# A hybrid GLA, convolution and expert step: segment 2 streamed earlier, half of segment 3 given to VectorE

### What does this kernel compute?

```python
mod = (cond @ w_mod + b_mod)[:, None, :]
sh1, sc1, g1, sh2, sc2, g2 = jnp.split(mod, 6, axis=-1)
m, s_f, s_b = _mixer(x * (1 + sc1) + sh1, s0_f, s0_b, *mixer_w)   # w_in, GLA, conv, w_out
x = _layernorm(DEEPNORM_ALPHA * x + g1 * m, ln1_g, ln1_b)
f = _moe(x * (1 + sc2) + sh2, *moe_w)
x = _layernorm(DEEPNORM_ALPHA * x + g2 * f, ln2_g, ln2_b)
...
# in _mixer: a depthwise convolution of 31 taps over 128 tokens, 1024 channels
u = pw[..., :CONV_W] * jax.nn.sigmoid(pw[..., CONV_W:])
u = lax.conv_general_dilated(u, w_dw[:, None, :], ...) + b_dw
```

### Which lines change?

A function `segment_units(p, u)` now says which segment units follow wide unit u of pass p. Segment 2's 16 units come in pass 1 (one or two behind each wide unit) and the first half of pass 2. Segment 3's K tiles 8 to 15 are VectorE's and come in the second half of pass 2 and the first of pass 3; tiles 0 to 7 stay with TensorE in pass 3. VectorE makes the eight new products between the convolution's operations, every twelfth from 48 to 132, in `segacc`, and TensorE adds that sum to bank 7 behind unit 1 of pass 4. The first of them overwrites segment 2's total in `segacc`. Segment 2's sum over partitions moves from behind unit 4 of pass 3 to behind unit 6 of pass 2 (bank 0 in place of 4), and VectorE takes it in after 36 convolution operations, not after 180. In the GLA part only segment 4's units remain between the small matmuls.

```diff
-SUM_BANK = 4
+SUM_BANK = 0
...
+SEG3_PE = 8
+
+
+def segment_units(p, u):
+    if p == 1:
+        return [(2, kt) for kt in ((3 * u) // 2, (3 * u) // 2 + 1)[:1 + u % 2]]
+    if p == 2:
+        return [(2, 12 + u)] if u < 4 else [(3, SEG3_PE + u - 4)]
+    if p == 3:
+        return [(3, u)] + ([(3, SEG3_PE + 4 + u)] if u < 4 else [])
+    return []
...
             for p in range(1, PASSES_IN):
-                wide_pass(win2, PASS_COL[p], seg=(None, 2, 2, 3, None)[p], kt0=8 * ((p - 1) % 2))
-            segment(3, range(8, KT))
+                wide_pass(win2, PASS_COL[p], p=p)
             segment(4)
...
-            pool.wait_ge(g1_ps, 1)
+            pool.wait_ge(seg3_sum, 1)
             nc.gpsimd.memset(attnT, 0.0).then_inc(s_zero, 1)
...
-            act.wait_ge(used, pass_end(3) + 1)
+            act.wait_ge(seg3_sum, 1)
             nc.scalar.copy(segrow, ps[7][:, :]).then_inc(seg_out, 1)
...
-                    if p == 4 and k == 2:
+                    if p == 3 and k == 2:
                         pe.wait_ge(g1_add, 1)
...
-                    if p == 3:
-                        seg_units(7, [u], end=8)
-                    elif p < 3:
-                        skip_unit()
-                    if p == 3 and u == 4:
+                    for s, kt in segment_units(p, u):
+                        if s == 3 and kt < SEG3_PE:
+                            seg_units(7, [kt], end=KT)
+                        else:
+                            skip_unit()
+                    if p == 4 and u == 1:
+                        pe.wait_ge(g1_acc, G * (2 * SEG_UNITS - SEG3_PE))
+                        for g in range(G):
+                            for q in range(NQ):
+                                last = mm(ps[7][seg_slice(q), :], rt[:, g, :], segacc[:, g, q * BANK:(q + 1) * BANK],
+                                          start=False, stop=(g == 1))
+                        last.then_inc(seg3_sum, 1)
+                    if p == 2 and u == 6:
+                        pe.wait_ge(uT_ev, 3)
                         pe.wait_ge(g1_acc, G * SEG_UNITS)
...
             conv_transposed(0)
-            seg_units(0, range(8, 12), first=8)
+            seg_units(0, range(0, 2))
             conv_transposed(1)
-            seg_units(0, range(12, 16), first=8)
+            seg_units(0, range(2, 4))
             conv_transposed(2)
             scores(0, 1)
             conv_transposed(3)
-            pe.wait_ge(seg_dve, 1)
-            seg_units(0, range(0, 2))
+            seg_units(0, range(4, 5))
             outputs(0, 1)
-            seg_units(0, range(2, 5))
+            seg_units(0, range(5, 8))
             decays(1, 0)
-            seg_units(0, range(5, 12))
+            seg_units(0, range(8, 12))
...
                 for g in range(G):
-                    if kt == 0:
+                    if kt == (SEG3_PE if s == 3 else 0):
                         last = v.tensor_scalar(acc[:, g, :], w, condT[:, kt, g:g + 1], None, ALU.mult)
...
-            for kt in range(8):
-                seg_product(kt)
+            for kt in range(11):
+                seg_product(2, kt)
...
-            seg_product(8)
-            seg_product(9)
+            for kt in range(11, 14):
+                seg_product(2, kt)
...
-                        if done % 6 == 0 and done <= 36:
-                            seg_product(9 + done // 6)
-                        if done == 180:
+                        if done in (6, 12):
+                            seg_product(2, 13 + done // 6)
+                        if done % 12 == 0 and 48 <= done <= 132:
+                            seg_product(3, SEG3_PE - 4 + done // 12)
+                        if done == 36:
                             dve.wait_ge(s_bmod, 32)
                             dve.wait_ge(g1_ps, 1)
                             v.tensor_tensor(modrow[:, 0, :], ps[SUM_BANK][:, :], modrow[:, 0, :], ALU.add).then_inc(g1_add, 1)
...
-                if gi == 0:
-                    dve.wait_ge(seg_add, 1)
-                    segment_in(3, 0, pass_end(4) + 8)
```

More of the change, by code:

```diff
@@ L64 @@
 SEG5_DVE = 8
-PE_UNITS = PRE_UNITS - SEG_UNITS - SEG5_DVE
+SEG3_PE = 8
[7 more added lines that the diff above has]
+    return []
+PE_UNITS = PRE_UNITS - SEG_UNITS - SEG5_DVE - (SEG_UNITS - SEG3_PE)
 MAX_EXTRA = G * P * 2 // (CAP + 1)
@@ L216, in hybrid_step @@
             "h1_prompt", "h1_sample")]
-        seg_out, seg_add, seg_dve = [sem(n) for n in ("seg_out", "seg_added", "seg_evacuated")]
+        seg_out, seg_add, seg_dve, seg3_sum = [sem(n) for n in ("seg_out", "seg_added", "seg_evacuated", "seg3_sum_ps")]
         g1_acc, g1_ps, g1_add, col_one = [sem(n) for n in ("g1_products", "g1_sum_ps", "g1_added", "one_columns")]
@@ L300, in segment @@
                     unit(ring[:, n % SLOTS, :], wmod2[kt * P:(kt + 1) * P, s * D:(s + 1) * D],
-                         s == 2 or s == 5 and kt < SEG5_DVE)
+                         s == 2 or s == 3 and kt >= SEG3_PE or s == 5 and kt < SEG5_DVE)
             def first_mod(qb):
@@ L309, in first_mod, with wide_pass @@
                              .rearrange("(i p) n -> p i n", i=4))
-            def wide_pass(w, col, us=range(PASS_UNITS), seg=None, kt0=0):
+            def wide_pass(w, col, us=range(PASS_UNITS), seg=None, p=0):
                 for i, u in enumerate(us):
@@ L314, in wide_pass @@
                          w[u * 256:(u + 1) * 256, col:col + 1024].rearrange("(i p) n -> p i n", i=2))
+                    for s, kt in segment_units(p, u):
+                        segment(s, [kt])
                     if seg is not None:
-                        segment(seg, [kt0 + i])
+                        segment(seg, [i])
             first_mod(0)
@@ L566, in _ @@
             act.dma_start(lnb, ln1_b[0].partition_broadcast(P)).then_inc(s_lnb, 16)
-            act.wait_ge(seg_dve, 3)
+            act.wait_ge(seg_dve, 2)
             keep(3, g2_row)
@@ L779, in after @@
                 def after(u):
-                    s = 2 + (p - 1) // 2
                     if u == 0 and p == 3:
                         pe.wait_ge(tap_rdy, 2)
-                    if p == 3:
-                        seg_units(7, [u], end=8)
-                    elif p < 3:
-                        skip_unit()
-                    if p == 3 and u == 4:
+                    for s, kt in segment_units(p, u):
+                        if s == 3 and kt < SEG3_PE:
[11 more added lines that the diff above has]
+                        pe.wait_ge(uT_ev, 3)
                         pe.wait_ge(g1_acc, G * SEG_UNITS)
@@ L956, in _ @@
                         pe.wait_ge(m_ev, 4)
-                        pe.wait_ge(g1_acc, G * (SEG_UNITS + SEG5_DVE))
+                        pe.wait_ge(g1_acc, G * (2 * SEG_UNITS - SEG3_PE + SEG5_DVE))
                         for h in range(G):
@@ L1090, in _ @@
             gather_half(0, 1)
-            pe.wait_ge(seg_dve, 3)
+            pe.wait_ge(seg_dve, 2)
             pe.wait_ge(places_rdy, 1)
@@ L1160, in _, with seg_product @@
             made = 0
-            def seg_product(kt, first=2 * SEG_UNITS + PASS_UNITS, acc=segacc):
+            places_of = {}
+            at = 2 * SEG_UNITS + PASS_UNITS
+            for p in range(1, PASSES_IN):
+                for u in range(PASS_UNITS):
+                    at += 1
+                    for key in segment_units(p, u):
+                        places_of[key] = at
+                        at += 1
+            for kt in range(SEG5_DVE):
+                places_of[5, kt] = PRE_UNITS - (SEG_UNITS - SEG5_DVE) - 2 * PASS_UNITS - SEG5_DVE + 2 * kt + 1
+            def seg_product(s, kt, acc=segacc):
                 nonlocal made
-                unit = first + 2 * kt + 1
+                unit = places_of[s, kt]
                 dve.wait_ge(slot[unit % SLOTS], 16 * (unit // SLOTS + 1))
@@ L1289, in _ @@
             gla(1, 0)
-            segment_in(4, 0, pass_end(4) + 8 + SEG_UNITS)
+            segment_in(4, 0, pass_end(4) + SEG_UNITS)
             for i in range(4):
@@ L1299, in _ @@
             dve.wait_ge(s_ln, 64)
-            dve.wait_ge(seg_dve, 2)
+            dve.wait_ge(seg_dve, 1)
             dve.wait_ge(seg_add, 1)
@@ L1306, in _ @@
             for kt in range(SEG5_DVE):
-                seg_product(kt, PRE_UNITS - (SEG_UNITS - SEG5_DVE) - 2 * PASS_UNITS - SEG5_DVE, seg5acc)
+                seg_product(5, kt, seg5acc)
             dve.wait_ge(g1_in, 32)
```

### What did one profiled run look like?

The page is one execution under the profiler, slowest core; times in us unless marked ns, Lnnn a source line. Parts: engine busy times, 40 slices in busy tenths (PEclk is TensorE's granted clock), DMA queues, the critical chain, the costliest instruction groups (busy, mean ns, idle before and its releaser), DMA issues.

```text
span 1635.3 us, 16927 instructions
## 1 busy us (share of the span) xinstructions
PE 1388.4 (85%) x6688; PEld 615.2 (38%) x6689; DVE 549.2 (34%) x927; ACT 126.7 (8%) x198; POOL 73.9 (5%) x22
## 2 busy tenths in 40 slices
PE   4989999998999977598787788997999786899963
PEld 2334444344444454342232133243453331444421
DVE  2104479962365255113221221231113211202315
ACT  0001200202310010000000000000000000000000
POOL 1000000440000006000000000000000000000000
PEclk7899999999999988799887889998999877999977
DMA  9996877653999389999999999999977999996993
GB/s 371 390 398 212 305 286 293 243 206 114 383 372 415 125 344 402 419 424 423 423 424 423 425 423 424 424 423 424 424 321 290 424 424 423 423 424 229 394 423 158
DMA packets 107139, 584.43 MB, mean 357 GB/s; under 512 B 13811, under 2 KB 16075, under 8 KB 47836
## 3 DMA queue, kind: packets, MB, share of 16 engines
q1 hardware_dynamic: 96640, 562.07, 85.5%
q10 hardware_dynamic: 10460, 21.85, 3.5%
HBM read 580.67 MB, written 3.21 MB: 357 GB/s over the span
## 4 chain that ended last, share of the span: by engine, by line
PE 57%; DMA 33%; DVE 3%; issue 3%; SPq 1%; POOL 1%; ACT 0%; DVEq 0%; ACTq 0%; POOLq 0%
PE bank L705 21%; DMA late<-in_w_e_down_dram 16%; PE bank L1012 12%; PE bank L1025 7%; DMA ring<-in_w_e_gate_dram 7%; DMA late<-in_w_e_up_dram 5%; PE bank L948 3%; PE bank L989 3%; DMA ring<-in_w_e_up_dram 3%; PE bank L644 2%; DMA ring<-in_w_in_dram 2%; PE bank L1052 1%; SPq L295 1%; DMA ring<-in_w_mod_dram 1%; PE bank L1086 1%
## 5 line engine op out<-in xcount | busy, mean ns | idle before, releaser
L1012 PE MATMUL bank<-ring,work 128*32 128x512 f32 (+2 forms) x1536 | 313.6, 686 | 90.6 <-DMA ring<-in_w_e_up_dram 36.8
L705 PE MATMUL bank<-ring,hT 128*128 128x512 f32 x768 | 339.7, 602 | 8.0 <-DMA ring<-in_w_in_dram 4.7
L705 PEld LDWEIGHTS bank<-ring,hT 128*128 128x128 f32 x768 | 147.0, 193 | 197.4 <-issue 193.4
L1012 PEld LDWEIGHTS bank<-ring,work 128*32 128x32 f32 (+2 forms) x1536 | 83.4, 130 | 303.8 <-issue 160.9
L989 PE MATMUL bank<-work,arena 128*128 128x128 f32 x1088 | 136.8, 287 | 4.4 <-DVE work L1452 4.4
L989 PEld LDWEIGHTS bank<-work,arena 128*128 128x128 f32 x1088 | 132.0, 202 | 21.1 <-issue 14.9
L1207 DVE SCALAR_TENSOR_TENSOR arena<-work,late,arena 128x256 f32<-128x256 f32 x240 | 95.9, 476 | 0.0
L1025 PE MATMUL bank<-ring,work 128*32 128x512 f32 (+2 forms) x512 | 89.1, 595 | 0.0
L1172 DVE SCALAR_TENSOR_TENSOR work<-ring,late,work 128x2048 f32<-128x2048 f32 x30 | 70.0, 2379 | 29.6 <-DMA ring<-in_w_mod_dram 29.6
L1499 DVE COPY work<-bank 128x512 f32<-128x512 f32 x11 | 7.6, 692 | 196.5 <-PE bank L1012 196.5
L1464 DVE COPY work<-bank 128x512 f32<-128x512 f32 x68 | 47.0, 691 | 78.7 <-PE bank L989 78.7
(11 more groups left out here) (248 smaller groups left out, 897.0 us busy)
## 6 DMA issues: line engine op xcount, KB each, us to landing
ring<-in_w_mod_dram SPq DMA_DIRECT2D x96, 1024.0 KB, 8.7
ring<-in_w_e_gate_dram SPq DMA_DIRECT2D x96, 1024.0 KB, 22.4
ring<-in_w_e_up_dram SPq DMA_DIRECT2D x96, 1024.0 KB, 23.9
ring<-in_w_e_down_dram SPq DMA_DIRECT2D x64, 1024.0 KB, 26.0
ring<-in_w_in_dram SPq DMA_DIRECT2D x40, 1024.0 KB, 5.1
hT<-in_w_e_down_dram SPq DMA_DIRECT2D x32, 1024.0 KB, 26.6
late<-in_w_e_down_dram SPq DMA_DIRECT2D x32, 1024.0 KB, 27.2
ring<-in_w_out_dram SPq DMA_DIRECT2D x16, 1024.0 KB, 11.4
```

Source lines behind the costliest of these rows:

```text
L705: last = mm(ps[bank[k]][:, :], hT[:, kt, g * P:(g + 1) * P], ring[:, n % SLOTS, i * 1024 + hf * BANK:i * 1024 + (hf + 1) * BANK], start=(k ...
L1012: last = mm(ps[bank][at:at + rows, :], XT[:, kt, 0:rows], buffer(i % DEEP)[:, k * 1024 + hf * BANK:k * 1024 + (hf + 1) * BANK], start=(i < ...
```

### How fast was the old version?

| | us |
|---|---|
| time, median of 3 runs | 1638.21 (1637.0 to 1639.56) |
| span of the profiled execution | 1635.3 |
| TensorE matmul busy | 1388.4 (85%) |
| VectorE busy | 549.2 (34%) |
| ScalarE busy | 126.7 (8%) |
| GpSimd busy | 73.9 (5%) |
| DMA: 584.43 MB, mean | 357 GB/s |

### What was expected?

TensorE, never resting through passes 1 to 4, was taken as the bound. Meeting VectorE 18 to 19 us later, less 6 us saved in the GLA part, loses 12 to 13 us: 1651 us, range 1642 to 1660.

### Did it help?

Slower: a run takes 1.0% more time than it did.

| | before | after |
|---|---|---|
| time, median, us | 1637.93 (1637.0 to 1639.56, 4 runs) | 1653.04 (1650.48 to 1655.63, 4 runs) |
| ratio to before, 95% interval | | 1.0102 (1.0088 to 1.0115) |
| the same once more, on another occasion | 1636.53 (17 runs) | 1653.76 (4 runs), 1.0098 (1.0075 to 1.012) |
| span of the profiled execution | 1635.3 | 1653.8 |

The account below looks back on a forecast made before the run.

Parts of the forecast that it names:

- the wait: Pass 2: VectorE wants segment 2's sum near 255, TensorE makes it at 266, so VectorE idles about 11 us.
- the starved ring: Pass 3: segment 3's eight VectorE units hold ring slots, one freed every 9.6 us, so TensorE is starved.
- The term for the GLA part: Between 400 and 450 us: eight segment units, about 7 us, leave TensorE's work, counted as 6 us saved.
- the convolution's end: VectorE's convolution, before ending at 355.4, ends near 388 through five added units, 24 us, and the idle time.
- The two engines would meet at about 389: Behind unit 4 of pass 4: TensorE and VectorE meet 18 to 19 us later than before.
- nothing behind hands them back: After the GLA part: the 12 to 13 us lost are not recovered later in the kernel.
- The strongest way to the other side: VectorE has more slack than given, the eight units just leave TensorE: 1633 us; faster by over 0.2% given 0.10.

Follow-up runs that it names:

- the old filling put back: Segment 4's units returned to their early GLA places: on the kernel with the sum earlier, 1643.57 us; with VectorE's units also all in pass 3, 1652.06 us.
- the sum taken in later: The kernel after, with VectorE taking in segment 2's sum after 48 convolution operations, not 36: 1646.99 us, ratio 1.0064.
- segment 2's half alone: The kernel before with only segment 2's earlier stream and sum, segment 3 left to TensorE: 1638.77 us, ratio 1.0014.

### Why was the prediction right, and where it was not?

The main cause. The change makes VectorE take in segment 2's sum over partitions after 36 of 248 convolution operations, but TensorE makes that sum only behind unit 6 of pass 2. VectorE stands still for 12.0 us, from 251.4 to 263.4. Behind that wait stand segment 3's units in the ring, which only VectorE can free; the queue of transfers stood for 23.2 us, and TensorE starved twice in pass 3, for 7.4 and 2.8 us. Moving the sum two units earlier, with not one product less, brought the time from 1.0102 to 1.0032 of the kernel before, and shifting four of VectorE's units by one wide unit as well brought it to 0.9993 (0.9982 to 1.0004).

The prediction had the direction, the wait and the starved ring right. The term for the GLA part failed. That the total, 1651 us, came so near 1653.0 is in part luck: the convolution's end was put 4 us too late, and slow units of TensorE that the prediction didn't have took its place. Point by point:

- *VectorE would wait about 11 us for the sum.* It waited 12.0. Right, with both ends some 3 us earlier than forecast (VectorE wanted the sum at 251.4, not 255, and had it at 263.4, not 266).
- *Its slots, freed one per 9.6 us, would starve TensorE in pass 3.* TensorE starved, and a slot came free every 9.3 us (twelve convolution operations 4.75, two products 4.53), against 8.1 us of TensorE's pace. That rate alone isn't enough, though: with the sum earlier and four units shifted VectorE had the same work for each unit, and pass 3 had no gap. The Trainium skill, "VectorE: DVE Perf Modes", section on the trn2 errata, gives VectorE 0.96 GHz and a fixed cost per instruction that large operands hide better. This trace agrees, with about 2.27 us from one product of 2048 elements to the next and 0.40 us from one convolution operation of 256 to the next, 1.04 ns for each further element.
- *The two engines would meet at about 389, 18 to 19 us late, because the convolution ends near 388.* TensorE was at its transposition at 389.0, against 370.4, which is 18.7 us; counted from pass 1's preparation on it is 20.3. The parts add up so: 1.8 us for VectorE's third unit of products ahead of its copies, gaps of 7.4 and 2.8, two slow wide units of 2.8 and 3.0 more, one new sum of 1.85, together 19.7 of 20.3. But the engines did not meet. The convolution ended at 383.6, and TensorE came later by itself. The prediction let five of VectorE's units, 24 us, delay the convolution; it was four, because one more of segment 2's products had gone ahead of the convolution, and with the wait taken out the convolution came 17.8 us later than before, counted from the same point. The two slow units, 5.8 us, which the prediction did not have, carried TensorE past that end: 389 came out by luck. With all of VectorE's units in pass 3 the slots held nothing up, and then the convolution's end did (a wait of 11.7 us), with the same time as after, 1.0112.
- *Eight units fewer in the GLA part are worth 6 us.* This term failed in the kernel after: the part took 98.8 us in place of 100.2, 1.4 less. The size can be had: with the sum earlier the same instructions took 93.7 us, 6.5 less. In the kernel after the granted clock was 0.85, 0.81 and 0.83 in three stretches of 10 us between 431 and 461, and 1.00 in the same part of the other. (The kernel before was at 0.83 in one stretch there too, so some of the 6.5 is clock.) The Trainium skill, "TensorE: Matmul & The Clock Gate", section on HAM oscillation, warns that waits between short bursts of matmuls throttle the clock and that the next burst then starts slowly. Behind the gaps of 7.4 and 2.8 us in pass 3 these traces agree. In the GLA part they agree only at times: behind the same wait of 2.44 us ahead of the outputs the first two matmuls took 1.19 us in the kernel after, both times that it was profiled, and 0.67 us with the sum earlier. That the missing units cause it is shown only in part. With the old filling put back that wait was 1.58 us and the first outputs ran at full clock in a version where they had not (0.67 us, not 1.19), but three versions without the filling kept their clock there as well.
- *12 to 13 us lost in all, 1651 us, and nothing behind hands them back.* The medians differ by 15.1 us, inside the range. By the profiles the kernel after is 18.9 us later at the output projection, and its profiled execution was the slowest of its four, so the terms above add up to more than the medians show. Nothing behind handed it back: from the output projection to the end the profiles take 1166.1 us after and 1164.9 before.
- *The strongest way to the other side: VectorE has the slack, 1633 us.* With the wait taken out and the units shifted it has: the convolution ends 1.2 us ahead of TensorE. But the gain was not there: 1636.4 beside 1637.3, within the interval. In its profile TensorE saves 3.8 us in the GLA part (B 96.4 for 100.2) and pays 4.2 ahead of it: 1.8 at the transpositions of `u`, 1.85 for the new sum, the rest not traced.

*Work, or the wait?* Taking 16 of the 38 us of added work away left a gap of 5.4 us and more than half of the delay at the transposition (11.6 of 20.3 us). With the wait out and the units shifted, six tiles on VectorE in place of eight gave 1.0016, no gain. Segment 2's earlier stream alone, with the same 12.0 us wait, cost 0.14%. It takes the wait and the held slots together.

Open: with the sum earlier alone, the profile is level with before at the output projection (+0.1 us), but the median is 0.3% above it and the runs spread over 12 us. Two gaps of 1.1 and 1.2 us in pass 3 were what the shift of four units took away, and with them went 0.4%. That the gaps are what spreads the runs doesn't follow: with six tiles on VectorE pass 3 had no gap, and the runs spread over 12 us all the same. Where the slower executions lose their time was not seen, since only one execution of each was profiled.

### What carries over to other kernels?

When two engines free slots of one ring in a fixed order, a wait of either stalls the loads of both. Put no wait for TensorE between an engine and the slots that it holds, or place the producer so that it is ready first: here two units of the loop made 0.7% of the time. Work handed to an engine that seems idle needs its place in the stream too: too early its units hold slots (gaps of 7.4 and 2.8 us), too late it starves (9.2 us). Look also at what fills the gaps: small matmuls taken from between dependent steps save their length only if the clock stays up (93.7 us or 98.8 us for the same part).

### What did the runs show of the hardware that was not expected?

Behind a wait of TensorE of 2.78 us the clock was at half (0.50): the next wide unit took 10.13 us in place of 7.13, and it was so again when the kernel was profiled once more (2.90 us, 10.05). With the sum taken in later, waits of 2.63 and 3.58 us were followed by 8.82 and 8.83 us. Waits of 1.14, 1.18 and 1.82 us in the same pass left the next unit at 7.13. The length of the wait doesn't settle it alone: the one of 2.44 us in the GLA part was followed by either level.

GpSimd's two additions of 128x512 took 16.06 us together before, beside convolution operations, and 27.84 us after, when VectorE's products of 2048 elements ran between them; nothing waited for them. With all of VectorE's units in pass 3 they took 38.10 us. But with segment 2's half alone, again beside convolution operations only, they took 8.56, half of what they took before, so what runs beside them is not all. Spans on GpSimd are rough, and it was not tested by itself.
